# Two of the four modulation sums of VectorE's first stage are made by GpSimd in the attention rows

## The chip, the cores and the metric

The kernel runs on one core of a Trainium2 chip. The time is device microseconds (us) of one execution; three runs of the kernel before gave 1465.92, 1469.74 and 1473.85, so the median is 1469.74 us. The trace is that of one further execution, which took 1472.32 us, of which 1470.3 us lie between its first and its last instruction (its span).

The engines are called PE (TensorE: matrix products and transposes), DVE (VectorE), ACT (ScalarE), POOL (GpSimd) and SP (SyncE, which issues nearly all DMAs). Each engine runs its own instruction list in order and waits on semaphores.

## The reference

One layer of a decoder over 1024 positions of width 1024, all float32:

```
c_act = silu(c)
mod = c_act @ w_mod + b_mod                  # 6 vectors of 1024: sh1, sc1, g1, sh2, sc2, g2
h = rmsnorm(x) * (1 + sc1) + sh1
q, k, v (8 heads), dsa_q, kv_lat, idx_q, idx_k, idx_w = split(h @ w_in)
A: stick-breaking attention, 8 heads x 64: weight = sigmoid(z) * prod(1 - sigmoid(z) of later keys)
B: sparse attention, 8 heads x 64: an indexer scores the keys, each query keeps its top 256
x = x + g1 * (concat(rmsnorm(A), rmsnorm(B)) @ w_o)
x = x + g2 * swiglu(rmsnorm(x) * (1 + sc2) + sh2)
out = rmsnorm(x) * (1 + sc_f) + sh_f         # sh_f, sc_f from c_act and w_mod_final
```

The change concerns `c_act @ w_mod` for the columns of g1 and of sh2, sc2 and g2. The column range from 2048 on is cut into eight pieces of 512 columns: pieces 0 and 1 are g1, 2 and 3 are sh2, 4 and 5 are sc2, 6 and 7 are g2.

## The kernel before

Products in float32 are made of two rounded parts, high and low, so every weight and every activation is split: ACT writes the high part, POOL or DVE subtracts it to get the low part.

The work goes in one long program per engine, with phases that follow each other without a barrier until the output projection:

- Phase 0 (`phase0`): x is normalised and transposed, sh1 and sc1 are made, and DVE writes the high and low halves of h in 16 steps. After each of the 16 steps DVE makes one modulation step (`modulation_step`, lines 430 to 441).
- Phase 1 (`phase1`): the projection. The first five column blocks of w_in are done at the start: two of index queries, then block 2 (index key and weights), then blocks 3 and 4 (the latent), written out by hand. PE then makes index scores of 24 (row block, index head) units (lines 698 and 699), ACT takes their ReLU, DVE sums them (lines 737 and 740), and DVE and ACT look for the 256th largest score of each query by 31 rounds of counting, while PE goes on with the other column blocks (line 105). DVE ends the phase by writing the selection into `score`.
- Attention (`attention`): 128 rows, 64 of group A and 64 of group B; a row is one 128-query block of one head, in the order of the heads, and in each head from the widest block (1024 keys) to the narrowest (128). So rows 8h to 8h+7 belong to head h. A planner gives every transposed block a PSUM bank. In a row r of group A, PE makes the logits (two rows ahead), ACT two sigmoids, DVE a scan over the row (`stick_left`, line 1189), POOL the product of the two (`a_rows`, line 1162); PE then transposes the products of four rows together (line 1314) and multiplies them by v (line 1330). The scan of row r waits for the product of row r-2, ACT's sigmoid of row r for the product of row r-3, and PE's transposes of a group of four rows for the product of the group's last row. Rows 0 to 3 of a head are its upper group, rows 4 to 7 its lower group.
- After that the output projection, the feed-forward part and the last norm, which the change does not touch.

A modulation step takes 128 of the 1024 rows of w_mod for 512 columns, multiplies each partition's row by its element of c_act and adds the result to an accumulator of 128x512. PE sums over the partitions later, in the output projection. Eight steps make one piece. In phase 0 and at the start of phase 1 a step is one DVE instruction (line 439; the first of a piece line 436). In the attention rows a step is two POOL instructions (product, line 1148, and sum, line 1152; the first of a piece only line 1148), placed in POOL's list right after the row's product:

```
return range(NMOD * (r - 1) // (NR - 4), NMOD * r // (NR - 4)) if 1 <= r <= NR - 4 else ()
```

`NMOD` is the number of those steps, `NR` is 128. `MODB` says how many pieces DVE makes; the other 8 - MODB are POOL's.

SP loads w_mod for DVE in parts of 1 MB (line 485, two parts to a piece, into the space that `score` takes later); part n waits until part n-2 has been used. These loads stand in SP's list between loads of w_in and the stacking of index queries and keys (`stack_q`, `double_k`, lines 463 and 470). For POOL SP loads 0.25 MB a step (line 1032), spread over the heads, where load n waits for the product of step n-2.

In phase 1 POOL's list at the place in question is: low part of w_in block 3, low half of index queries 1 (`proj_lo`, line 625), low part of block 4 (`win_lo`, line 413), low half of the index key (`proj_lo`). `double_k` waits for the last of these, and SP's load of block 5 of w_in (line 396) stands behind it. ACT's list has the high part of block 5 (line 404) ahead of the first ReLU of the scores.

Of the kernel before, what the change touches and what calls it, by code (L numbers as in the profile page):

```python
# [52 lines left out]
R_BMOD, R_N1, R_N2, R_KV, R_SBG, R_DG, R_C, R_BF, R_FG = 0, 48, 56, 64, 66, 70, 74, 82, 98  # L53
NROWS = R_FG + KD

MODB = 4


def soff(i):
# [242 lines left out]
def phase1(nc, k, g, A, scr, before, load_first_head):  # L302

    with ExitStack() as ctx:
# [71 lines left out]
        m01 = k.sem("first_blocks")  # L376
        fwl = k.sems("wmod_early_loaded", 2)
        fmd = k.sem("mod_early_step")
        NF = 2 * 4

        w_in = A["w_in"][0].rearrange("(t p) n -> p t n", p=P)

# [7 lines left out]
        def load_weights(sp, i, n):  # L390

            if n >= 2:
                sp.wait_ge(wlo, i + (n - 1))
            c = fixed[n] if n < N1 else P * (n - N1)
            src = w_in[:, :, bass.ds(i * P + c, P)] if n >= N1 else w_in[:, :, c:c + width(n)]
            sp.dma_start(raw[:, n % 2, :, 0:width(n)], src).then_inc(raw_loaded[n % 2], 16)
# [33 lines left out]
        def modulation_step(dve, m):  # L430
            n, x = m // 4, m % 4
            c, t = n // 2, 4 * (n % 2) + x
            if x == 0:
                dve.wait_ge(fwl[n % 2], 16 * (n // 2 + 1))
            if t == 0:
                ins = dve.tensor_scalar(g.macc[c], fw[:, n % 2, x], g.csil[:, 0:1], None, ALU.mult)
            else:
                dve.wait_ge(fmd, m)
                ins = dve.scalar_tensor_tensor(out=g.macc[c], in0=fw[:, n % 2, x], scalar=g.csil[:, t:t + 1],
                                               in1=g.macc[c], op0=ALU.mult, op1=ALU.add)  # L440
            ins.then_inc(fmd, 1)
# [15 lines left out]
        def sync(sp):  # L457
            def stack_q(n):

                for part, ready, top in ((evh, hi, 0), (evl, lo, HD)):  # L460
                    sp.wait_ge(ready, n + 1)
                    for j in range(2):
                        sp.dma_start(qis[top:top + HD, 2 * n + j, :].bitcast(F32),
                                     part[HD * j:HD * j + HD, n % 2].bitcast(F32)).then_inc(spill[n % 2], 16)

            def double_k():
                for part, ready, dst in ((evh, hi, kih), (evl, lo, kil)):
                    sp.wait_ge(ready, T_IKW + 1)
                    for top in (0, HD):
                        sp.dma_start(dst[top:top + HD].bitcast(F32), part[0:HD, 0].bitcast(F32)).then_inc(spill[0], 16)  # L470

            def store(i, n):

                for x, (part, ready) in enumerate(((evh, hi), (evl, lo))):
                    sp.wait_ge(ready, i + (n + 1))
                    sp.dma_start(scr[bass.ds(i + (n - N1), 1), x].rearrange("a p n -> (a p) n"),
                                 part[:, n % 2].bitcast(F32)).then_inc(spill[n % 2], 16)

            def load_mod(n):

                if n >= 2:
                    sp.wait_ge(fmd, 4 * (n - 1))
                c = 2 * D + HALF * (n // 2)
                src = A["w_mod"][0].rearrange("(t p) n -> p t n", p=P)
                sp.dma_start(fw[:, n % 2], src[:, 4 * (n % 2):4 * (n % 2) + 4, c:c + HALF]).then_inc(fwl[n % 2], 16)

            load_mod(0)
            load_mod(1)
            load_weights(sp, 0, 2)
            load_weights(sp, 0, 3)  # L490
            for n in range(2, 7):
                load_mod(n)
            stack_q(0)
            load_weights(sp, 0, 4)
            load_mod(7)
            stack_q(1)
            double_k()
            for n in range(5, N1 + 3):
                load_weights(sp, 0, n)
            sp.dma_start(wkr[:, :, 0:HD], A["w_uk"][0].rearrange("(t p) n -> p t n", p=P)).then_inc(kvw, 16)  # L500
            sp.dma_start(wkr[:, :, HD:P], A["w_uv"][0].rearrange("(t p) n -> p t n", p=P)).then_inc(kvw, 16)
            with sp.Fori(0, NL - 4, 2) as i:
                for j in range(2):
                    load_weights(sp, i, N1 + 3 + j)
                    store(i, N1 + j)
            load_weights(sp, NL - 4, N1 + 3)
            for j in range(2):
                store(NL - 4, N1 + j)
            sp.wait_ge(kvp, 1)
            sp.wait_ge(spill[1], base_spill[1] + 32 * 5)  # L510
            load_first_head(sp)
            for j in range(2):
                store(NL - 2, N1 + j)
            sp.wait_ge(kdl, 1)
            sp.dma_start(g.kdl[HD:P].bitcast(F32), g.kdl[0:HD].bitcast(F32)).then_inc(kdup, 16)
            for s in range(2):
                sp.wait_ge(spill[s], base_spill[s] + 16 * NL)
# [98 lines left out]
        def gpsimd(pool):  # L616
# [18 lines left out]

            pool.wait_ge(fmd, 4 * NF)
            for i in range(2):
# [90 lines left out]
        def vector(dve):  # L728
            for m in range(2 * KD, 4 * NF):
                modulation_step(dve, m)  # L730
            dve.wait_ge(fmd, 4 * NF)
            for u, (i, h) in enumerate(units):
# [87 lines left out]
            for i in range(2, NT):  # L820
# [12 lines left out]
                                              op0=ALU.mult, op1=ALU.min))  # L833

        p = Programs(sync, scalar, gpsimd, tensor, vector)
        p.proj, p.full, p.kdh, p.kdup, p.NALL, p.vdc = proj, full, kdh, kdup, N1 + NL, vdc
        p.modulation_step = modulation_step
# [49 lines left out]
def attention(nc, k, g, A, scr, p1, base):  # L887
# [104 lines left out]

    NMOD = KD * (8 - MODB)

# [31 lines left out]
    def sync(sp):  # L1026
        def load_mod(n):
            if n >= 2:
                sp.wait_ge(mpr, n - 1)
            col = 2 * D + HALF * (MODB + n // KD)  # L1030
            t = n % KD
# [104 lines left out]
    def gpsimd(pool):  # L1136
# [6 lines left out]
        def modulate(n):  # L1143
            c, t = MODB + n // KD, n % KD
            pool.wait_ge(wml[n % 2], 16 * (n // 2 + 1))
            if added:
                pool.wait_ge(mad, added)
            pool.tensor_tensor(prod[:] if t else g.macc[c], wm[:, n % 2],
                               g.csil[:, t:t + 1].to_broadcast([P, HALF]), ALU.mult).then_inc(mpr, 1)
            if t:  # L1150
                pool.wait_ge(mpr, n + 1)
                pool.tensor_tensor(g.macc[c], g.macc[c], prod[:], ALU.add).then_inc(mad, 1)
            return 1 if t else 0
# [194 lines left out]
def phase4(nc, ctx, k, g, A, modf, then):  # L1348
# [41 lines left out]
    fmo = k.sem("mod_final_stored")  # L1390
    NF, FY = 4 * KD, 8

# [3 lines left out]
    def final_steps(n):  # L1396
        return range(NF * n // FY, NF * (n + 1) // FY) if n < FY else ()

# [10 lines left out]
    def sync(sp):  # L1409
# [16 lines left out]
        for n in range(NY):  # L1426
            for f in final_steps(n):
                load_final(f)
            if n == FY:
                sp.wait_ge(fmd, NF)  # L1430
                sp.dma_start(modf[:, half(3)], fa[:]).then_inc(fmo, 16)
# [1090 lines left out]
def emit(nc, A, out):  # L2522
    with ExitStack() as ctx:
# [15 lines left out]
        with ExitStack() as co:  # L2539
# [5 lines left out]
            with ExitStack() as c03:  # L2545
# [14 lines left out]
                with ExitStack() as c01:  # L2560
                    g.hTh = sbuf(nc, c01, "hTh", [P, KD, SEQ], F32R)
                    g.hTl = sbuf(nc, c01, "hTl", [P, KD, SEQ], F32R)
                    g.dist = c01.enter_context(nc.sbuf_tensor("dist", [P, SEQ], F32, side="right"))
                    g.tneg_f = c01.enter_context(nc.sbuf_tensor("tneg_f", [P, P], F32, side="right"))
                    then = Names()
                    p0 = phase0(nc, k, g, A, base, then)
                    p1 = phase1(nc, k, g, A, scr, p0, lambda sp: pa.load_head(sp, 0))
                    then.modulation_step = p1.modulation_step
                    then.first_loads, then.first_highs = p1.first_loads, p1.first_highs
                    then.first_lows, then.first_products = p1.first_lows, p1.first_products  # L2570
# [104 lines left out]
```

## Time and profile before

| what | us |
|---|---|
| median of three runs (lowest, highest) | 1469.74 (1465.92, 1473.85) |
| profiled execution, its own time | 1472.32 |
| span of the profiled execution | 1470.3 |
| PE busy | 1346.0 (92%) |
| DVE busy | 1023.6 (70%) |
| POOL busy | 691.0 (47%) |
| ACT busy | 675.8 (46%) |
| phase 1, from the first scores to the end of the selection (about) | 113 to 357 |
| rows of group A (about) | 357 to 520 |
| rows of group B (about) | 520 to 680 |

Busy times are added over the span; an engine that waits is not busy. A timeline row gives start, duration, engine, line, operation, what it writes and reads, shape and how many instructions of the kind follow each other; in square brackets stands how long the engine was idle before it, and what ended that idle time.

### The profile page before, as it was taken

To read this page: it belongs to the slowest core of one execution; us is meant where nothing else is said; L and a number is where in the kernel's file an instruction comes from. 1 tells how busy PE (TensorE), PEld (TensorE's weight loads), DVE (VectorE), ACT (ScalarE), POOL (GpSimd) and SP (SyncE) were. 2 spreads that over 40 slices of the span, in tenths; PEclk is the share of its full clock that TensorE was granted. 3 is DMA by queue.
4 is the path that set the end of the run, shared out by engine and by line. 5 is a ranking of instruction groups with operands and counts; after the bars stand their busy time and mean duration, and the time that the engine had idled before them with its cause. 6 is when DMAs were issued, how large, how long until landed. Compare 5 with 4: busy or idle time off the path is not lost.

```text
span 1470.3 us, 18478 instructions
## 1 busy us (share of the span) xinstructions
PE 1346.0 (92%) x6181; PEld 1070.2 (73%) x6181; DVE 1023.6 (70%) x1476; ACT 675.8 (46%) x1132; POOL 691.0 (47%) x606
## 2 busy tenths in 40 slices
PE   1788999995999999997998899999999999999997
PEld 1556888884666666665886678888888888887885
DVE  4858669999676755455475997666666666478787
ACT  4425577753677655555213833333233334254332
POOL 1253354465677743231001245555555556577552
PEclk9798799997999999999899999999999999999999
DMA  8680134446554232211663235444444446879432
GB/s 336 199 217 19 58 117 136 133 148 188 144 144 129 53 99 72 58 37 45 241 212 104 88 138 187 150 150 149 154 150 161 153 157 214 326 298 329 156 114 115
DMA packets 124266, 223.34 MB, mean 152 GB/s; under 512 B 9323, under 2 KB 52437, under 8 KB 123925
## 3 DMA queue, kind: packets, MB, share of 16 engines
q1 hardware_dynamic: 124180, 222.27, 45.8%
q8 instruction: 46, 0.75, 0.2%
q14 instruction: 40, 0.32, 0.1%
HBM read 160.90 MB, written 57.93 MB: 149 GB/s over the span
## 4 chain that ended last, share of the span: by engine, by line
PE 41%; DVE 7%; issue 2%; DMA 1%; ACT 1%; POOL 0%; DVEq 0%; POOLq 0%; ACTq 0%
PE ps_out L2165 25%; PE ps_out L2191 12%; PE ps_out L1502 2%; PE ps_out L1518 1%; DVE mod_acc_final L1585 1%; DMA scr_mod_final<-mod_acc_final 1%; DVE y_full L1606 1%; DVE wgu_lo L2272 0%; ACT square_junk L2083 0%; DVE x L2427 0%; DVE y_gated L1618 0%; DVE down_part L2425 0%; DVE h_sum_t L2239 0%; DVE h_t_full L2239 0%; DVE x L2449 0%
## 5 line engine op out<-in xcount | busy, mean ns | idle before, releaser
L2099 POOL TENSOR_TENSOR dn_lo<-dn_raw,dn_hi 128x512 fp32r<-128x512 f32 x77 | 126.5, 1660 | 67.5 <-ACT dn_hi L2005 67.4
L1862 POOL TENSOR_TENSOR wgu_lo<-wgu_raw,wgu_hi 128x512 fp32r<-128x512 f32 x66 | 97.3, 1481 | 128.2 <-ACT wgu_hi L1854 128.2
L1854 ACT ACTIVATE wgu_hi<-wgu_sum 128x512 fp32r<-128x512 f32 x88 | 55.2, 632 | 199.0 <-DVE wgu_sum L2255 80.0
L2165 PE MATMUL ps_out<-h_b_t_hi,wgu_hi 128*128 128x512 f32 x352 | 137.9, 392 | 6.6 <-DVE h_b_t_lo L2243 2.6
L2165 PE MATMUL ps_out<-h_b_t_hi,wgu_lo 128*128 128x512 f32 x352 | 137.7, 391 | 0.0
L2165 PE MATMUL ps_out<-h_b_t_lo,wgu_hi 128*128 128x512 f32 x352 | 137.6, 391 | 0.0
L2005 ACT ACTIVATE dn_hi<-dn_raw 128x1024 fp32r<-128x1024 f32 x77 | 81.2, 1062 | 114.4 <-PE ps_out L2191 58.0
L413 POOL TENSOR_TENSOR win_lo<-win_raw,win_hi 128x256 fp32r<-128x256 f32 (+1 forms) x84 | 63.3, 784 | 138.8 <-ACT win_hi L404 138.8
L2191 PE MATMUL ps_out<-dn_hi 128*128 128x512 f32 x308 | 120.2, 390 | 0.0
L2191 PE MATMUL ps_out<-dn_hi,dn_lo 128*128 128x512 f32 x308 | 119.8, 389 | 0.0
L2191 PE MATMUL ps_out<-dn_lo,dn_hi 128*128 128x512 f32 x308 | 119.8, 389 | 0.0
L2323 DVE TENSOR_TENSOR dn_lo<-dn_raw,dn_hi 128x512 fp32r<-128x512 f32 x77 | 84.6, 1131 | 44.7 <-ACT dn_hi L2005 44.7
L748 DVE TENSOR_SCALAR_CACHE_REDUCE cmp_junk<-score,thr 128x768 uint8<-128x768 f32 (+3 forms) x96 | 103.8, 1131 | 1.1
L1162 POOL TENSOR_TENSOR a_rows<-beta,stick_left 128x1024 f32<-128x1024 f32 (+3 forms) x64 | 76.6, 1205 | 46.4 <-DVE stick_left L1189 26.7
L105 PE MATMUL ps_proj<-hTh,win_hi 128*128 128x512 f32 (+1 forms) x304 | 95.9, 397 | 2.8 <-POOL win_lo L413 2.8
L1862 POOL TENSOR_TENSOR wgu_lo<-wgu_sum,wgu_hi 128x512 fp32r<-128x512 f32 x40 | 60.7, 1519 | 76.2 <-ACT wgu_hi L1854 76.2
L105 PE MATMUL ps_proj<-hTl,win_hi 128*128 128x512 f32 (+1 forms) x304 | 95.0, 394 | 0.0
L105 PE MATMUL ps_proj<-hTh,win_lo 128*128 128x512 f32 (+1 forms) x304 | 94.8, 393 | 0.0
L1189 DVE TENSOR_TENSOR_SCAN stick_left<-ps_z,scan_zero 128x1024 f32<-128x1024 f32 (+3 forms) x64 | 85.6, 1347 | 10.2 <-POOL a_rows L1162 7.7
L2165 PEld LDWEIGHTS ps_out<-h_b_t_hi,wgu_hi 128*128 128x128 f32 x352 | 66.5, 189 | 21.6 <-issue 5.2
L560 ACT ACTIVATE cmp_junk<-score,thr 128x384 int8<-128x384 f32 (+2 forms) x93 | 66.0, 711 | 32.6 <-DVE thr L772 32.5
L2165 PEld LDWEIGHTS ps_out<-h_b_t_lo,wgu_hi 128*128 128x128 f32 x352 | 66.4, 189 | 13.8
(320 smaller groups left out, 3606.9 us busy)
## 6 DMA issues: line engine op xcount, KB each, us to landing
scr_act_sums<-act_sums SPq DMA_DIRECT2D x11, 1792.0 KB, 7.0
dn_raw<-scr_act_sums SPq DMA_DIRECT2D x77, 256.0 KB, 5.4
wgu_raw<-in_w_gate_dram SPq DMA_DIRECT2D x11, 1024.0 KB, 5.5
wgu_raw<-in_w_up_dram SPq DMA_DIRECT2D x11, 1024.0 KB, 5.5
wd_sums<-in_w_down_dram SPq DMA_DIRECT2D x11, 1024.0 KB, 5.0
scr_wd_sums<-wd_sums SPq DMA_DIRECT2D x11, 1024.0 KB, 4.1
dn_raw<-scr_wd_sums SPq DMA_DIRECT2D x44, 256.0 KB, 7.1
win_raw<-in_w_in_dram SPq DMA_DIRECT2D x20, 512.0 KB, 4.4
```

The source lines that it names most:

```text
L105: last = pe.matmul(ps[:, s], w[:, t, :], x[:, t, s], start=(t == 0 and w is wh and x is xh), stop=(t == KD - 1 and w is wl))
L413: last = pool.tensor_tensor(wl[:, n % 2, t:t + 2, 0:w], raw[:, n % 2, t:t + 2, 0:w], wh[:, n % 2, t:t + 2, 0:w].bitcast(F32), ALU.subtract)
L560: last = act.activation(junk[:, w].bitcast(mybir.dt.int8), g.score[:, w], ACT.Sign, scale=-1.0, bias=thr[:, c:c + 1].bitcast(F32), accum_o ...
L748: last = dve.tensor_scalar(junk[:, w], g.score[:, w], at(i - 2), None, op, ALU.add, accum_out=cnt[:, i - 2:i - 1])
L1162: pool.tensor_tensor(a[gr % 2][:, rows[r][1] % 4, 0:w], bt[:, r % NB, 0:w], pb[:, r % NPB, SEQ - w + 1:SEQ + 1], ALU.mult).then_inc(mul, 1)
L1189: dve.tensor_tensor_scan(pb[:, r % NPB, SEQ - w:SEQ][:, ::-1], z[:, r % NZ, 0:w][:, ::-1], zero[:].to_broadcast([P, w]), 1.0, ALU.mult, AL ...
L1862: pool.tensor_tensor(sl[slot(m, x)][:], src, sh[slot(m, x)][:].bitcast(F32), ALU.subtract).then_inc(wlp, 1)
L2005: act.activation(bh[q % NSLOT][:], braw[entry(q)][:], ACT.Copy).then_inc(dhi, 1)
L2099: pool.tensor_tensor(bl[q % NSLOT][:, 1], braw[entry(q)][:, 1], bh[q % NSLOT][:, 1].bitcast(F32), ALU.subtract).then_inc(dlw, 1)
L2165: last = pe.matmul(bank(m, b), a[s][:, t], h[x][t // 2][:, t % 2], start=(fresh and t == 0 and a is sh and h is hh), stop=(t == 3 and a is ...
L2191: last = pe.matmul(ps[:, y], a[s][:, 0, P * b:P * b + P], w[s][:, 1], start=(fresh and q % NPR == 0 and a is bh and w is bh), stop=(q % NP ...
L2323: dve.tensor_tensor(bl[q % NSLOT][:, 0], braw[entry(q)][:, 0], bh[q % NSLOT][:, 0].bitcast(F32), ALU.subtract).then_inc(dla, 1)
```

## The change

```diff
-MODB = 4
+MODB = 2
@@ phase1
-        NF = 2 * 4
+        NF = 2 * MODB
@@ phase1, sync
             load_mod(1)
             load_weights(sp, 0, 2)
             load_weights(sp, 0, 3)
-            for n in range(2, 7):
+            for n in range(2, NF):
                 load_mod(n)
             stack_q(0)
             load_weights(sp, 0, 4)
-            load_mod(7)
             stack_q(1)
             double_k()
```

The pieces 2 and 3 (the vector sh2) go from DVE to POOL. DVE keeps the 16 steps of phase 0 and has none at the start of phase 1; SP has four loads of 1 MB less there. POOL has 48 steps in the attention rows in place of 32. They are spread over the rows by the same formula, so that all of them change their rows: in group A there are now 24 steps in place of 16, three in a head where there were two (in head 3 four where there were three).

DVE's list at the end of phase 0 (`hTl` is the last low half of h, `score` the first index score), before:

```order
L290 CAST hTh<-hfull 128x512
L292 TENSOR_TENSOR hTl<-hfull,hTh 128x512
L439 SCALAR_TENSOR_TENSOR mod_acc_early<-score,csil,mod_acc_early 128x512
L436 TENSOR_SCALAR mod_acc_early<-score,csil 128x512
L439 SCALAR_TENSOR_TENSOR mod_acc_early<-score,csil,mod_acc_early 128x512 x7
L436 TENSOR_SCALAR mod_acc_early<-score,csil 128x512
L439 SCALAR_TENSOR_TENSOR mod_acc_early<-score,csil,mod_acc_early 128x512 x7
L737 TENSOR_SCALAR score<-relu,wtok 128x384
L740 SCALAR_TENSOR_TENSOR score<-relu,wtok,score 128x384 x3
```

and now:

```order
L290 CAST hTh<-hfull 128x512
L292 TENSOR_TENSOR hTl<-hfull,hTh 128x512
L439 SCALAR_TENSOR_TENSOR mod_acc_early<-score,csil,mod_acc_early 128x512
L736 TENSOR_SCALAR score<-relu,wtok 128x384
L739 SCALAR_TENSOR_TENSOR score<-relu,wtok,score 128x384 x3
```

The 16 instructions between phase 0 and the first score are gone (lines behind the edit have numbers smaller by one).

POOL's list in head 6 of group A (rows 48 to 55, one `a_rows` each, from 1024 to 128 wide), before:

```order
L1162 TENSOR_TENSOR a_rows_61<-beta,stick_left 128x1024
L1162 TENSOR_TENSOR a_rows_61<-beta,stick_left 128x896
L1162 TENSOR_TENSOR a_rows_61<-beta,stick_left 128x768
L1162 TENSOR_TENSOR a_rows_61<-beta,stick_left 128x640
L1148 TENSOR_TENSOR mod_prod_c<-wmod_c,csil 128x512
L1152 TENSOR_TENSOR mod_acc_late<-mod_acc_late,mod_prod_c 128x512
L1162 TENSOR_TENSOR a_rows_62<-beta,stick_left 128x512
L1162 TENSOR_TENSOR a_rows_62<-beta,stick_left 128x384
L1162 TENSOR_TENSOR a_rows_62<-beta,stick_left 128x256
L1162 TENSOR_TENSOR a_rows_62<-beta,stick_left 128x128
L1148 TENSOR_TENSOR mod_prod_c<-wmod_c,csil 128x512
L1152 TENSOR_TENSOR mod_acc_late<-mod_acc_late,mod_prod_c 128x512
```

and now, to its narrowest row:

```order
L1161 TENSOR_TENSOR a_rows_61<-beta,stick_left 128x1024
L1161 TENSOR_TENSOR a_rows_61<-beta,stick_left 128x896
L1161 TENSOR_TENSOR a_rows_61<-beta,stick_left 128x768
L1147 TENSOR_TENSOR mod_prod_c<-wmod_c,csil 128x512
L1151 TENSOR_TENSOR mod_acc_late<-mod_acc_late,mod_prod_c 128x512
L1161 TENSOR_TENSOR a_rows_61<-beta,stick_left 128x640
L1161 TENSOR_TENSOR a_rows_62<-beta,stick_left 128x512
L1147 TENSOR_TENSOR mod_prod_c<-wmod_c,csil 128x512
L1151 TENSOR_TENSOR mod_acc_late<-mod_acc_late,mod_prod_c 128x512
L1161 TENSOR_TENSOR a_rows_62<-beta,stick_left 128x384
L1161 TENSOR_TENSOR a_rows_62<-beta,stick_left 128x256
L1161 TENSOR_TENSOR a_rows_62<-beta,stick_left 128x128
```

The step that stood behind the 640-wide row stands ahead of it now, another stands behind the 512-wide row, and the one at the head's end stays. In the other heads the steps stand behind these rows of the head (0 is the 1024-wide one; "s" is the first step of a piece, one instruction): before head 0: 4s; heads 1 and 2: 0, 4; head 3: 0, 4, 7; head 4: 3s, 7; heads 5 and 6: 3, 7; head 7: 3, 6. Now head 0: 3s, 6; heads 1 and 2: 0, 3, 5; head 3: 0s, 2, 5, 7; head 4: 2, 5, 7; head 5: 2, 4s, 7; head 6: 2, 4, 7; head 7: 1, 4, 6. POOL's own other work in the heads stays where it was: a low half of the output (line 1172) at row 7 of heads 2, 4 and 6 and row 1 of heads 3, 5 and 7, and a sum of squares (line 1178) at row 7 of heads 4 and 6 and row 3 of heads 5 and 7.

## Rows read from the trace of the kernel before

**Rows 1.** The page's head: span of the profiled execution.
```profile
span 1470.3 us, 18478 instructions
```
**Rows 2.** The timeline of DVE at the end of the early modulation steps.
```profile
96.09 4.67 DVE L439 SCALAR_TENSOR_TENSOR mod_acc_early<-score,csil,mod_acc_early 128x512 f32<-128x512 f32 x4 [5.71 <-DMA score<-in_w_mod_dram]
```
**Rows 3.** The timeline of POOL: subtractions beside those steps, and one later alone.
```profile
95.33 3.73 POOL L413 TENSOR_TENSOR win_lo<-win_raw,win_hi 128x256 fp32r<-128x256 f32 x4 [2.28 <-ACT win_hi L404]
99.02 3.72 POOL L625 TENSOR_TENSOR proj_lo<-proj_full,proj_hi 68x256 fp32r<-68x256 f32 x4
...
162.63 2.79 POOL L413 TENSOR_TENSOR win_lo<-win_raw,win_hi 128x256 fp32r<-128x256 f32 x4 [7.32 <-ACT win_hi L404]
```
**Rows 4.** The timeline of SP's DMA issues: the next blocks of w_in.
```profile
103.91 10.18 SPq L396 DMA_DIRECT2D win_raw<-in_w_in_dram  x3
```
**Rows 5.** The timeline of ACT ahead of the first index score.
```profile
109.79 1.06 ACT L404 ACTIVATE win_hi<-win_raw 128x1024 fp32r<-128x1024 f32 x1 [3.95 <-DMA win_raw<-in_w_in_dram]
```
**Rows 6.** Busy time by stretch, phase 1 (stretch, its length, PE, PEld, DVE, ACT, POOL, PE's clock).
```profile
139.00:300.00 161.00, 160.24 (x715) 134.41 (x714) 131.42 (x284) 108.11 (x228) 72.89 (x101) 0.95 0.32 105
```
**Rows 7.** The timeline of DVE: scans of group A.
```profile
357.01 4.20 DVE L1189 TENSOR_TENSOR_SCAN stick_left<-ps_z,scan_zero 128x1024 f32<-128x1024 f32 x2
...
375.51 2.28 DVE L1189 TENSOR_TENSOR_SCAN stick_left<-ps_z,scan_zero 128x1024 f32<-128x1024 f32 x1
...
477.24 2.29 DVE L1189 TENSOR_TENSOR_SCAN stick_left<-ps_z,scan_zero 128x1024 f32<-128x1024 f32 x1
```
**Rows 8.** Instructions of the early accumulator on DVE: count, ns min/median/max, first and last start.
```profile
L439 DVE SCALAR_TENSOR_TENSOR mod_acc_early<-score,csil,mod_acc_early x28: 744/750/1231, 51.6 to 99.6; 128x512 f32<-128x512 f32 x28
```
**Rows 9.** The same for POOL's two lines in group A.
```profile
L1148 POOL TENSOR_TENSOR mod_prod_c<-wmod_c,csil x14: 1039/1040/1046, 380.8 to 516.7; 128x512 f32<-128x512 f32 x14
...
L1152 POOL TENSOR_TENSOR mod_acc_late<-mod_acc_late,mod_prod_c x14: 1272/1286/1302, 381.9 to 517.9; 128x512 f32<-128x512 f32 x14
```
**Rows 10.** Busy time by stretch, heads 5 and 6 (columns as in Rows 6).
```profile
459.70:480.30 20.60, 18.27 (x94) 12.34 (x93) 14.43 (x17) 13.37 (x24) 16.61 (x14) 1.00 0.58 162
480.30:500.90 20.60, 19.41 (x110) 14.36 (x109) 14.72 (x17) 15.56 (x27) 16.59 (x14) 1.00 0.19 52
```
**Rows 11.** The timeline of POOL in head 6.
```profile
486.98 1.55 POOL L1162 TENSOR_TENSOR a_rows<-beta,stick_left 128x768 f32<-128x768 f32 x1 [2.71 <-DVE stick_left L1189]
488.83 1.32 POOL L1162 TENSOR_TENSOR a_rows<-beta,stick_left 128x640 f32<-128x640 f32 x1 [0.30 <-DVE stick_left L1189]
490.11 1.04 POOL L1148 TENSOR_TENSOR mod_prod_c<-wmod_c,csil 128x512 f32<-128x512 f32 x1
...
492.47 2.60 POOL L1162 TENSOR_TENSOR a_rows<-beta,stick_left 128x512 f32<-128x512 f32 x3
```
**Rows 12.** The timeline of PE: first transposes of an upper group, heads 3, 5 and 6.
```profile
429.31 0.63 PE L1314 MATMUL ps_at<-ident,a_rows 128*128 128x128 f32 x4 [0.77 <-POOL a_rows L1162]
...
469.57 0.63 PE L1314 MATMUL ps_at<-ident,a_rows 128*128 128x128 f32 x4 [0.38 <-POOL a_rows L1162]
...
491.10 0.60 PE L1314 MATMUL ps_at<-ident,a_rows 128*128 128x128 f32 x4
```
**Rows 13.** The timeline of POOL in heads 3 and 5.
```profile
426.35 4.04 POOL L1162 TENSOR_TENSOR a_rows<-beta,stick_left 128x768 f32<-128x768 f32 x3
...
466.26 1.54 POOL L1162 TENSOR_TENSOR a_rows<-beta,stick_left 128x768 f32<-128x768 f32 x1 [1.32 <-DVE stick_left L1189]
...
473.00 2.59 POOL L1162 TENSOR_TENSOR a_rows<-beta,stick_left 128x512 f32<-128x512 f32 x3
```
**Rows 14.** The timeline of DVE in heads 3 and 5: a scan, and one that waits.
```profile
423.78 1.74 DVE L1189 TENSOR_TENSOR_SCAN stick_left<-ps_z,scan_zero 128x768 f32<-128x768 f32 x1
...
474.19 0.69 DVE L1189 TENSOR_TENSOR_SCAN stick_left<-ps_z,scan_zero 128x256 f32<-128x256 f32 x1 [2.23 <-POOL a_rows L1162]
```
**Rows 15.** The timeline of PE behind that wait in head 5, lower group.
```profile
475.52 0.66 PE L1314 MATMUL ps_z<-ident,a_rows 128*128 128x128 f32 x4 [0.69 <-DVE aT L1208]
```
**Rows 16.** The timeline of POOL in group B.
```profile
573.62 1.29 POOL L1172 TENSOR_TENSOR o_dT_lo<-o_full,o_dT_hi 128x512 fp32r<-128x512 f32 x1 [15.08 <-ACT o_dT_hi L1126]
```

## The prediction

> **What bounds the kernel now.** I read the page's engine table first: PE is busy 92% of the span of 1470.3 us [rows 1], but not alike everywhere, so the question is what each of the two stages that the change touches waits for. Next came the timelines of DVE and POOL around the steps that go, the timelines of SP and ACT behind them, and at last, head by head, the timelines of POOL and PE in group A. The reader is to see three things.
>
> First, the start of phase 1 is bound neither by PE nor by DVE's modulation steps as such. ACT sits idle for 3.95 us until block 5 of w_in lands, at 109.79 [rows 5]; the first ReLU of the index scores stands behind that in ACT's list, and the scores, the search for the 256th largest and the selection follow from it. When DVE has written the selection, its first scan of the attention rows follows at 357.01 with no idle time before it [rows 7]. What brings that load forward moves the scans forward.
>
> Second, block 5's load stands in SP's list behind the doubling of the index key, which waits for POOL's low half of the index key. That ends at 99.02 + 3.72 = 102.74 [rows 3], and the load is issued 1.17 us later, at 103.91 [rows 4].
>
> Third, in heads 3 to 7 of group A PE is the busiest engine: 18.27 and 19.41 of 20.6 us in heads 5 and 6, while POOL has 16.6 [rows 10]. But POOL decides when PE gets an upper group: PE's first transposes in heads 3 and 5 waited 0.77 and 0.38 us for POOL's product, those of head 6 waited for nothing [rows 12].
>
> **The steps that go.** Sixteen DVE instructions leave the start of phase 1: 14 sums of 0.75 us alone [rows 8] and 2 shorter first products; a good 10 us when undisturbed, more beside POOL. That is not the gain. DVE has no other work between phase 0 and the first score, so nearly all of it lies in idle time. What counts is what they do to POOL. The last four sums ran from 96.09 to 100.76, 1.17 us each [rows 2], beside two subtractions of POOL, whose eight instructions took 3.73 and 3.72 us; the same subtraction with DVE idle took 2.79 [rows 3]. So both engines slowed each other, and without the sums POOL ends 0.94 + 0.93 = 1.9 us earlier. SP's load, ACT's high half and the first ReLU follow one to one: **-1.9 us**. What is late next is the same chain, only earlier; PE had nothing to do there. Bounds: 0 if the load lands no earlier, and the 3.95 us that ACT waits [rows 5] if the load also lands sooner than it did. I take 1.9, since it is measured on the instructions themselves. The four 1 MB loads that SP loses are hidden: their readers are the sums that go, and the load of block 4 was not late, since its high half waited for PE's product.
>
> A rule bears on this. The Trainium skill, "SBUF — State Buffer", section "Who interferes with whom", says that a DVE instruction with two SBUF inputs and a GpSimd instruction that reads SBUF exclude each other, and that the loser is fully blocked. The rows show less than that: both ran on, at 1.17 for 0.75 us and 3.73 for 2.79 [rows 2, 3]. By the rule the four sums would hold POOL for 4 x 0.75 = 3.0 us, and the change would come out 1.1 us better than by the rows.
>
> **The steps that come, group B.** Eight more POOL steps lie in rows 64 to 127. There POOL idles 15.08 us at a time until ACT has written the high half of an output [rows 16]; a step is 1.04 + 1.286 us [rows 9]. That idle time hides them: 0. Bound: if the cover were gone, 8 x 2.36 = 18.9 us. SP issues their loads at least eight rows ahead, so no step waits for its data.
>
> **The steps that come, group A.** Here stand 24 steps for 16, one in each first step of a piece without a sum: 8 x 2.36 - 1.28 = **17.6 us** more on POOL, with 2.36 the time from the step's start to the next product, 492.47 - 490.11 [rows 11]. What of it reaches the end depends on the row that the step stands behind. PE's transposes of an upper group wait for the 640-wide product, so a step behind the 768-wide row is ahead of something PE wants, and one behind the 640- or 512-wide row is not. The lag from product to PE I read in head 3: 426.35 + 1.54 + 1.32 = 429.21 for the two products, PE at 429.31, so 0.10 us [rows 11 to 13].
>
> Head 6: the 768-wide product starts at 486.98 and takes 1.55; with the step behind it the 640-wide one ends at 486.98 + 1.55 + 2.36 + 1.32 = 492.21, and PE starts at 492.31 instead of 491.10: +1.21 [rows 11, 12]. It is not the whole 2.36, because the product was ready 0.95 us before PE came. Head 4 repeats head 6's rows, its step moves from behind row 3 to behind row 2 too: +1.21. Head 5: 466.26 + 1.54 + 2.36 + 1.32 + 0.10 = 471.58 instead of 469.57: +2.01 [rows 12, 13]. There the old step behind row 3 made the 512-wide product late (473.00), behind which a scan waited 2.23 us and PE 0.69 us [rows 13 to 15]; that stall goes, so +2.01 - 0.69 = +1.32. Head 3: the step is new; the 768-wide scan ends at 423.78 + 1.74 = 425.52 [rows 14], and from there 1.54 + 2.36 + 1.32 + 0.10 gives 430.84 instead of 429.31: +1.53 [rows 12]. In heads 0 to 2 the new steps stand behind rows 3 and 5 or later, ahead of no upper group: 0. In head 7 one comes two rows ahead of the group's end and a stall in the lower group goes: taken as 0. Since PE has under 2.5 us to spare in such a head [rows 10], I let each delay through whole. Sum 1.53 + 1.21 + 1.32 + 1.21 = **+5.3 us**. Bounds: -0.7 if only the stall of head 5 goes, +17.6 if every added microsecond lands on the path. I take 5.3, as it follows the waits.
>
> The scans beside the steps do not slow: a 1024-wide one took 2.28 and 2.29 us, POOL being idle at the first and busy at the second [rows 7].
>
> On the price of a step: the Trainium skill, "GPSIMD Engine Reference", section "8. Key points", speaks against the change, with DVE about twice as fast at elementwise work. By that a sum of 0.75 would be 1.5 us on POOL, and the 17.6 us only some 12; the rows have 2.36, three times DVE's, because POOL's step is two instructions, so the rows decide.
>
> **Sum.** -1.9 + 5.3 = +3.4 us against the profiled execution's 1472.32, so 1475.7; that execution lies 2.6 above the median, to which I add the same: 1469.74 + 3.4 = **1473.1 us**.
>
> **Rivals.** *The steps stay hidden.* For it: POOL is idle 4 us in each of heads 5 and 6 [rows 10], and the 0.95 us of room in head 6 shows that lists can absorb a step. Against it: heads 3 and 5 had no room. Then only the head start is left: 1469.74 - 1.9 = 1467.8. Chance 0.20.
>
> *POOL becomes the bound of group A, slower.* The place is the chain scan, product, scan: the scan of row r waits for the product of row r-2, so a late product holds DVE, then the next product, and PE's dense list never catches up. For it: the 2.23 us wait in head 5 [rows 14] came from one step. It decides from the point where POOL's 16.6 us and one more step, 18.97, meet the waits between its products. Whole price: 17.6 - 1.9 = +15.7, 1485.4; more likely half to whole, +8 to +16. Chance 0.18.
>
> *The early gain is larger.* PE's granted clock is 0.95 on average from 139 to 300 [rows 6], so at two levels (1.2 and 2.4 GHz) a tenth of those 161 us runs at the lower. If a shorter idle time before the scores changed that, up to 161 x 0.05 = 8 us would come back, 1469.74 - 8 = 1461.7 without late cost. Nothing shows that the stretch depends on the 1.9 us. Chance 0.08.
>
> **How the numbers follow.** The forecast has 0.54. A measurement of this kernel tells a change from none at about 0.5%, 7.3 us, that is outside 1462.4 to 1477.1. Faster: the clock rival, 0.08. Slower: the POOL-bound rival, 0.18, and 0.04 of the forecast's upper tail, 0.22. The rest, 0.70, is no change. The range goes from 1465 (the hidden case and some of the clock's) to 1483 (most of the POOL-bound case).
>
> **What would show it.** In the new profile POOL's two subtractions before 102 take 2.8 us each, block 5's load is issued near 102.0 and the first scan starts near 355.1. PE's first transposes of the upper groups of heads 3 to 6 wait for POOL; the steps from first scan to first row of group B stretch by some 5 us. The forecast is wrong if the first scan has not moved by about 2 us, if those transposes do not wait, or if scans in all heads wait for POOL.

## The result and the profile after

| | runs | median, us | ratio to before, 95% interval |
|---|---|---|---|
| before | 13 | 1471.31 | |
| after | 13 | 1475.42 | 1.0026 [1.0014, 1.0038] |

By the ratio in the table the change makes the kernel 0.26% slower, 3.8 us of 1471.3, with an interval of 2.1 to 5.6 (the two medians differ by 4.1); the forecast was +3.4. It is a small loss that 13 runs of each can tell from nothing. The profiled execution of after took 1479.40 us and lies 4 us above its median, so stages are compared below, not spans. Its span is 7.4 us longer than that of before; 5.4 of them are there when group B's first row sum is copied (at 547.51, before at 542.15), and the other 2.0 come behind group B, in parts that the change does not touch.

The start of phase 1 after the change, first POOL, then SP, then ACT [rows 3 to 5]:

```profile
96.25 2.81 POOL L413 TENSOR_TENSOR win_lo<-win_raw,win_hi 128x256 fp32r<-128x256 f32 x4 [5.66 <-ACT win_hi L404]
99.02 2.82 POOL L624 TENSOR_TENSOR proj_lo<-proj_full,proj_hi 68x256 fp32r<-68x256 f32 x4
...
103.02 10.15 SPq L396 DMA_DIRECT2D win_raw<-in_w_in_dram  x3
...
108.86 1.06 ACT L404 ACTIVATE win_hi<-win_raw 128x1024 fp32r<-128x1024 f32 x1 [2.15 <-DMA win_raw<-in_w_in_dram]
```

This execution comes to POOL's first subtraction 0.92 us later than the one before did (96.25 against 95.33), yet issues block 5's load 0.89 us earlier. Counted from that subtraction the load moved from 8.58 to 6.77 us: 1.81 us won, the two subtractions being 2.8 us long as foreseen.

Then group A. PE's first transposes of the upper group, heads 3 to 6, after [rows 12]; the bracket is PE's idle time and what ended it:

```profile
428.54 0.63 PE L1313 MATMUL ps_at<-ident,a_rows 128*128 128x128 f32 x4 [2.37 <-POOL a_rows L1161]
450.36 0.63 PE L1313 MATMUL ps_at<-ident,a_rows 128*128 128x128 f32 x4 [1.05 <-POOL a_rows L1161]
472.04 1.08 PE L1313 MATMUL ps_at<-ident,a_rows 128*128 128x128 f32 x4 [2.38 <-POOL a_rows L1161]
496.81 0.63 PE L1313 MATMUL ps_at<-ident,a_rows 128*128 128x128 f32 x4 [1.05 <-POOL a_rows L1161]
```

All four wait for POOL's product now, the first and the third 2.4 us, which were 0.77 and 0.38 before. The third differs: its four transposes took 1.08 us in place of 0.63. Busy time of heads 3 to 6, each from its first scan to the next head's, before and then after (stretch, its length, PE, PEld, DVE, ACT, POOL, PE's granted clock):

```profile
415.77:435.84 20.07, 18.03 (x94) 12.38 (x93) 14.31 (x17) 13.84 (x24) 16.40 (x15) 1.00 0.57 154
435.84:456.43 20.59, 19.40 (x110) 14.36 (x109) 14.62 (x17) 15.73 (x27) 13.47 (x12) 1.00 0.47 115
456.43:477.24 20.81, 18.48 (x96) 12.55 (x94) 14.39 (x17) 13.55 (x24) 18.24 (x16) 1.00 0.61 166
477.24:497.75 20.51, 19.32 (x109) 14.27 (x108) 14.72 (x16) 14.99 (x27) 15.07 (x14) 1.00 0.28 71
```
```profile
413.54:435.07 21.53, 17.89 (x93) 12.24 (x93) 14.21 (x16) 14.68 (x25) 18.68 (x17) 1.00 0.64 177
435.07:456.90 21.83, 19.59 (x110) 14.27 (x109) 14.63 (x18) 15.28 (x26) 16.33 (x15) 1.00 0.44 110
456.90:481.52 24.62, 20.97 (x94) 15.15 (x93) 14.41 (x17) 14.38 (x24) 20.96 (x18) 0.86 0.61 165
481.52:503.34 21.82, 19.58 (x110) 14.27 (x109) 14.72 (x17) 15.04 (x26) 15.37 (x14) 1.00 0.34 83
```

The heads got longer by 1.46, 1.24, 3.81 and 1.31 us, 7.8 in all. In head 5 PE's granted clock is 0.86: part of the head ran at the lower of its two levels (1.2 and 2.4 GHz). The transposes show where, on PE after the wait:

```profile
474.84 1.06 PE L1313 MATMUL ps_at<-ident,a_rows 128*128 128x128 f32 x4
475.69 1.06 PE L1313 MATMUL ps_z<-ident,a_rows 128*128 128x128 f32 x4
...
480.08 0.60 PE L1313 MATMUL ps_z<-ident,a_rows 128*128 128x128 f32 x4
```

1.06 us for four up to 475.69, 0.60 at 480.08. The other heads changed little: head 0 by +0.05, head 1 by +0.64, head 2 by -0.49, head 7 to group B's first output by -0.24.

### The profile page after: what moved, and what is told of

It is laid out like the page before. It is cut to its first block, busy times and chain, and to the rows that moved or that the text cites. A ratio compares the mean times of both kernels' runs of the same rounds, so it can differ in the third digit from the quotient of the medians.

```text
span 1477.7 us, 18517 instructions
## 1 busy us (share of the span) xinstructions
PE 1350.4 (91%) x6181; PEld 1074.6 (73%) x6181; DVE 1008.9 (68%) x1460; ACT 676.0 (46%) x1132; POOL 718.5 (49%) x636
## 4 chain that ended last, share of the span: by engine, by line
PE 42%; DVE 6%; issue 2%; DMA 1%; ACT 1%; POOL 0%; DVEq 0%; POOLq 0%; SPq 0%; ACTq 0%
PE ps_out L2164 26%; PE ps_out L2190 12%; PE ps_out L1501 2%; PE ps_out L1517 1%; DVE mod_acc_final L1584 1%; DMA scr_mod_final<-mod_acc_final 1%; DVE y_full L1605 1%; ACT square_junk L2082 0%; DVE x L2426 0%; DVE y_gated L1617 0%; DVE down_part L2424 0%; DVE wgu_lo L2271 0%; DVE h_sum_t L2238 0%; DVE h_t_full L2238 0%; PE ps_out L1533 0%
## 5 line engine op out<-in xcount | busy, mean ns | idle before, releaser
L2164 PEld LDWEIGHTS ps_out<-h_b_t_hi,wgu_hi 128*128 128x128 f32 x352 | 66.5, 189 | 21.5 <-issue 5.2
```

Of the source, the lines that this page charges most:

```text
L2164: last = pe.matmul(bank(m, b), a[s][:, t], h[x][t // 2][:, t % 2], start=(fresh and t == 0 and a is sh and h is hh), stop=(t == 3 and a is ...
```

## The experiments

**The early half alone.** `MODB` stays 4, but phase 1 has only the loads and sums of pieces 0 and 1 (the loop of the loads is cut as in the change, not shown here). The vector sh2 is left out: the sums of g1 are read in its place.

```diff
-        NF = 2 * 4
+        NF = 2 * 2
-            g.macc = [early[:, c] for c in range(4)]
+            g.macc = [early[:, c % 2] for c in range(4)]
```

> Only the first half of the change: DVE's 16 sums and their four loads are gone from the start of phase 1, and POOL keeps the 32 steps of before in their rows. The vector sh2 is left out (the sums of g1 are read in its place). Theory (the four sums slow POOL's subtractions, and the head start goes through): 1.9 us faster than before, ratio 0.9987; POOL's subtractions before 102 us take 2.8 us, the first scan starts near 354 to 355, group A is as long as before. Rival (most of it is the 4 MB of loads and the clock, so the gain is larger): 3.5 us or more, ratio under 0.9977. Rival (nothing comes through): ratio 1.000.

Measured: 0.9983 [0.9969, 0.9996], 2.5 us faster. The first scan starts at 353.1, heads 3 to 6 have the lengths of before (20.10, 20.58, 20.80, 20.51). The head start is real; with an interval of 0.6 to 4.6 us its size fits 1.9 as well as 3.5.

**The late half alone.** Before with `MODB = 2` for the attention rows only.

```diff
-MODB = 4
+MODB = 2
...
         NF = 2 * 4
```

> Only the second half: DVE keeps its 16 sums at the start of phase 1, and POOL has the 48 steps of the changed kernel in the same rows (sh2 is made twice). Theory (a step behind the 768-wide row delays PE's next group): 5.3 to 8 us slower than before, ratio 1.0036 to 1.0054, all of it in heads 3 to 6: head 3 +1.5, head 4 +1.2, head 6 +1.3, and head 5 +1.3 by the wait alone. If the drop of PE's granted clock in head 5 of the changed kernel comes from the 2.4 us wait it shows again, and head 5 costs 3.8; if it was chance, head 5 costs 1.3 and its clock stays at 1.00. Rival (POOL's added work as such): 10 us or more, spread over all heads of both groups.

Measured: 1.0047 [1.0029, 1.0066], 6.9 us slower (4.3 to 9.7). With the 2.5 us gained by the other half that makes +4.4, against +3.8 for the whole change; the intervals are wider than the difference. PE in heads 3 and 5, and these two heads:

```profile
430.50 1.04 PE L1314 MATMUL ps_at<-ident,a_rows 128*128 128x128 f32 x4 [2.37 <-POOL a_rows L1162]
...
475.65 1.09 PE L1314 MATMUL ps_at<-ident,a_rows 128*128 128x128 f32 x4 [2.37 <-POOL a_rows L1162]
```
```profile
415.50:438.68 23.18, 19.55 (x94) 13.92 (x93) 14.33 (x16) 14.75 (x25) 19.78 (x17) 0.93 0.64 181
...
460.51:485.10 24.59, 20.95 (x94) 15.16 (x93) 14.41 (x18) 14.38 (x24) 20.96 (x18) 0.86 0.59 167
```

The low clock behind the 2.4 us wait comes again in head 5, and here in head 3 too, where after had none: head 3 costs 3.11 with it and 1.46 without.

**The sums delayed, nothing taken away.**

```diff
             for m in range(2 * KD, 4 * NF):
+                if m == 4 * NF - 4:
+                    dve.wait_ge(lo, T_IKW + 1)
                 modulation_step(dve, m)
```

> The kernel before with nothing taken away: DVE's last four early sums wait until POOL has written the low half of the index key, so they run in DVE's idle time behind it. Theory (it is those four sums beside POOL's two subtractions that cost the head start): the whole head start of the changed kernel comes without the change, 1.9 us faster than before, ratio 0.9987; POOL's two subtractions take 2.8 us each, the load of block 5 is issued 1.8 us earlier against POOL's first of them. Rival (it is the loads that are gone, or DVE's absence as a whole): no gain, ratio 1.000.

Measured: 0.9986 [0.9975, 0.9996], 2.1 us faster. POOL and SP:

```profile
94.28 2.81 POOL L413 TENSOR_TENSOR win_lo<-win_raw,win_hi 128x256 fp32r<-128x256 f32 x4 [0.73 <-ACT win_hi L404]
97.05 2.82 POOL L625 TENSOR_TENSOR proj_lo<-proj_full,proj_hi 68x256 fp32r<-68x256 f32 x4
...
101.05 2.14 SPq L396 DMA_DIRECT2D win_raw<-in_w_in_dram  x2
```

Subtraction to load again 6.77 us, with all 16 sums and all loads in place. So what costs the head start is the four sums beside POOL, and four instructions held back for some microseconds give a gain of the same size, as far as the intervals can tell (0.6 to 3.7 us here), without moving any work.

**The added steps in group B.** After with a list of rows for the steps: the 16 of before in group A, 32 in group B. `mods_by`, which groups SP's loads, counts the same list. In this run and those that follow, the list takes the place of the formula; where a cut shows a list with a minus, it is the one that the formula gives, and `...` marks rows left out.

```diff
-        return range(NMOD * (r - 1) // (NR - 4), NMOD * r // (NR - 4)) if 1 <= r <= NR - 4 else ()
+        return [n for n, at in enumerate(STEP_ROWS) if at == r]
```

> The changed kernel with other rows for POOL's steps: the 16 rows of before in group A, and 32 steps in group B (every second row) in place of 24. Theory (only steps behind the 768-wide row of a head cost, and group B hides them): the late cost is gone, the head start is left, 1.9 us faster than before, ratio 0.9987, and PE's first transposes of an upper group wait at most 0.8 us. Rival (each added step costs wherever it stands): about as the changed kernel, ratio 1.0026.

Measured: 0.9987 [0.9976, 0.9998]. The late cost is gone: heads 3 to 6 are as long as before (20.09, 20.58, 20.81, 20.49), and PE's first transposes of their upper groups wait 0.80 us at most.

**The rows moved, no work added.** Before, with rows 35, 43, 51, 59 of the list changed to 34, 42, 50, 58.

```diff
-STEP_ROWS = [..., 35, 39, 43, 47, 51, 55, 59, 62, ...]
+STEP_ROWS = [..., 34, 39, 42, 47, 50, 55, 58, 62, ...]
```

> The kernel before with its 32 steps and its 16 early sums; only in heads 4 to 7 POOL's step behind the 640-wide row (row 3) stands one row earlier, behind the 768-wide row. No work is added. Theory (the row decides, not the amount): head 4 nearly nothing (its step there is a single instruction), heads 5 and 6 +1.3 and +1.2 by the wait, head 7 about +1.2, together some 3.7 us slower, ratio 1.0025, and up to 2.5 us more for each head in which PE's wait grows to 2.4 us and the granted clock falls behind it. Rival (the amount of POOL's work decides): ratio 1.000.

Measured: 1.0042 [1.0028, 1.0057], 6.2 us slower. PE in heads 5, 6 and 7, and the stretches of head 5 and from head 7 on:

```profile
467.90 0.63 PE L1315 MATMUL ps_at<-ident,a_rows 128*128 128x128 f32 x4 [2.37 <-POOL a_rows L1163]
489.72 0.63 PE L1315 MATMUL ps_at<-ident,a_rows 128*128 128x128 f32 x4 [1.04 <-POOL a_rows L1163]
511.39 1.09 PE L1315 MATMUL ps_at<-ident,a_rows 128*128 128x128 f32 x4 [2.37 <-POOL a_rows L1163]
```
```profile
452.77:474.43 21.66, 18.04 (x94) 12.39 (x93) 14.20 (x17) 14.23 (x24) 19.29 (x17) 1.00 0.51 143
...
496.25:539.78 43.53, 38.77 (x184) 26.26 (x182) 24.82 (x42) 24.40 (x48) 25.25 (x22) 0.96 0.27 80
```

Four steps one row earlier, with an interval of 4.1 to 8.4 us, cost as much as the change's whole late half was forecast to. Head 5 has the same wait as after, but the full clock, and is 0.85 us longer than before, not 3.81: the 94 products and transposes recorded in it kept PE busy for 18.04 us, where the same number in after took 20.97. (After has one POOL step more in this head, behind the 512-wide row; head 6, which has such a step more in after too, is 21.82 us long in both kernels.) Head 4, whose moved step is a single instruction, did not get longer (20.58). Head 7 met the low clock.

**The amount kept, the rows moved.** After, with the 24 steps of group A kept in their heads, but in heads 3 to 7 none between the 896-wide and the 640-wide product.

```diff
-STEP_ROWS = [..., 24, 26, 29, 31, 34, 37, 39, 42, 44, 47, 50, 52, 55, 57, 60, 62, ...]
+STEP_ROWS = [..., 24, 28, 29, 31, 36, 37, 39, 44, 45, 47, 52, 53, 55, 60, 61, 62, ...]
```

> The changed kernel, its 24 steps of group A kept in the same heads, but none of heads 3 to 7 stands between the 896-wide row and the end of the 640-wide one: they stand behind rows 0, 4, 5, 6 or 7 (in head 3 and nowhere else one stands behind row 4 that stood behind row 2, and so on). Theory (the row decides): the late cost goes though POOL has the same work, and with the head start it is 1 to 3 us faster than before, ratio 0.998 to 0.9995; PE's waits for POOL ahead of an upper group are under 0.8 us. Rival (the amount decides): as the changed kernel, ratio 1.0026.

Measured: 0.9980 [0.9965, 0.9995], 2.9 us faster than before and, by the two ratios to before, 6.8 faster than after, with the same POOL work. Heads 3 to 7 are within 0.4 us of before (20.15, 20.33, 20.45, 20.69, 40.95). PE in heads 3, 5 and 7:

```profile
422.64 0.63 PE L1314 MATMUL ps_at<-ident,a_rows 128*128 128x128 f32 x4 [0.38 <-POOL a_rows L1162]
463.06 0.63 PE L1314 MATMUL ps_at<-ident,a_rows 128*128 128x128 f32 x4 [0.55 <-POOL a_rows L1162]
504.20 0.63 PE L1314 MATMUL ps_at<-ident,a_rows 128*128 128x128 f32 x4 [0.55 <-POOL a_rows L1162]
```

**One step back by one row.** After, with head 5's step behind the 640-wide row (42 to 43).

```diff
-STEP_ROWS = [..., 39, 42, 44, ...]
+STEP_ROWS = [..., 39, 43, 44, ...]
```

> The changed kernel with one step moved by one row: in head 5 it stands behind the 640-wide row again. Theory (the 2.38 us wait of PE there lets the granted clock fall): the clock of head 5 is 1.00 again, the head is 20.8 to 21.5 us long in place of 24.6, so 3 to 4 us faster than the changed kernel, ratio to before about 1.000. Rival (the low clock of head 5 is chance and belongs to the place in the program): the head shows a clock under 0.9 without the wait, and only 1.3 us are won, ratio 1.0017.

Measured: 1.0007 [0.9994, 1.0020], by the ratios 2.8 us under after; the two intervals overlap, so the run times alone would not carry this, and the trace is the better witness. PE's waits in heads 3 and 5, and the heads:

```profile
423.83 0.63 PE L1314 MATMUL ps_at<-ident,a_rows 128*128 128x128 f32 x4 [2.37 <-POOL a_rows L1162]
...
466.94 0.63 PE L1314 MATMUL ps_at<-ident,a_rows 128*128 128x128 f32 x4 [0.38 <-POOL a_rows L1162]
```
```profile
408.84:431.97 23.13, 19.50 (x93) 13.66 (x93) 14.33 (x17) 14.69 (x25) 19.68 (x17) 0.93 0.54 153
...
453.80:475.48 21.68, 19.34 (x97) 12.93 (x96) 14.48 (x17) 13.67 (x24) 19.86 (x18) 1.00 0.53 152
```

Without the wait head 5 has the full clock and is 2.94 us shorter than in after. It is still 0.87 us longer than before and above the 21.5 that was expected: with steps behind the 640- and the 512-wide row, one row later was not free here. Head 3, whose wait stayed, met the low clock here, 1.5 us behind the wait (its transposes take 0.63 us at 423.83 and 0.98 at 425.29).

**The better rows and the delayed sums.** Before with the sums delayed and all 32 steps in group B.

```diff
-STEP_ROWS = [4, 8, 12, ..., 121, 124]
+STEP_ROWS = [66, 68, 70, 72, ..., 121, 123, 124]
+                if m == 4 * NF - 4:
+                    dve.wait_ge(lo, T_IKW + 1)
```

> No modulation sum is moved to POOL (VectorE makes four pieces as before), but the last four early sums wait for the low half of the index key, and all 32 of POOL's steps stand in the rows of group B, none in group A. Theory: the head start of 1.9 to 3 us, and in group A the waits on POOL in heads 3, 5 and 7 (0.77, 0.38 and 0.38) and the two stalls of 0.69 and 0.81 us behind them go: 3 us, together 5 to 6 us faster than before, ratio 0.996. Rival (group A is set by PE and the chain of scans, POOL's steps of before cost nothing there): only the head start, ratio 0.9985.

> The same rows for POOL's steps and the last four early sums delayed, again, on the chip of the run beside it. Theory (the two gains add): about 2 us faster than the kernel beside it, ratio to before 0.996 to 0.997. Rival (the head start is worth nothing once group A is empty): as the kernel beside it.

Measured: 0.9961 [0.9948, 0.9973], and 0.9945 [0.9929, 0.9962] the second time.

**Those rows alone**, the sums where they were, twice.

> The kernel before, its 16 early sums where they were; only POOL's 32 steps all stand in the rows of group B. It tells what POOL's steps of before cost in group A. Theory: the heads of group A together are 2.9 us shorter, as in the kernel with delayed sums and the same rows, so ratio 0.998. Rival (that kernel's gain is more than the sum, through the earlier start): under 1 us, ratio 0.9995.

> The same kernel as in the run with POOL's 32 steps in group B, again, since its gain was more than twice what its heads show. If the heads are all there is (2.4 us without head 0): ratio 0.9975 to 0.999. If emptying group A of steps gains elsewhere too: 0.995 again.

Measured: 0.9951 [0.9936, 0.9966], then 0.9972 [0.9959, 0.9985]. In the first trace the heads of group A show 2.4 us less without head 0 (19.68, 20.58, 19.68, 20.58, 19.66, 20.58 for heads 1 to 6, and 40.06 for head 7, which was 40.94); 1.15 of them are in head 5, whose two steps before stood behind the 640-wide and the last row; head 6, with the same two rows, shows none. The runs show 4 to 7: the interval of the second, 2.2 to 6.0 us, holds 2.4, that of the first, 5.0 to 9.4, does not, so whether the rows give more than their heads show stays open. Whether the two gains add stays open too: measured side by side, the kernel with delayed sums is 4.0 us ahead (1463.81 against 1467.80), but in the first two measurements, made apart, the rows alone have the lower ratio.

**The change with all 48 steps in group B.**

```diff
+STEP_ROWS = [66, 67, 68, 69, 71, 72, 73, 74, 76, ..., 123, 124]
```

> The changed kernel's 48 POOL steps, all in group B (three in four rows), none in group A. Theory (group B hides steps wherever they stand): the head start and the empty group A, 5 to 6 us faster than before, ratio 0.996, and group B as long as in the kernel before. Rival (group B has room for two steps a head but not for six, 14 of its 20 us): group B gets longer by 1 us a head or more, 3 us slower than before or worse, ratio 1.002 or above.

Measured: 0.9937 [0.9924, 0.9950], from five runs of it. Group B did not stretch. ACT's first and twelfth copy of a row sum there, of before, after and this kernel:

```profile
542.15 0.59 ACT L1121 ACTIVATE rsum_spread<-ps_at 64x512 f32<-64x512 f32 x1 [3.52 <-PE ps_at L1337]
...
651.13 0.59 ACT L1121 ACTIVATE rsum_spread<-ps_at 64x512 f32<-64x512 f32 x1 [1.16 <-PE ps_at L1337]
```
```profile
547.51 0.59 ACT L1120 ACTIVATE rsum_spread<-ps_at 64x512 f32<-64x512 f32 x1 [3.52 <-PE ps_at L1336]
...
656.50 0.59 ACT L1120 ACTIVATE rsum_spread<-ps_at 64x512 f32<-64x512 f32 x1 [1.16 <-PE ps_at L1336]
```
```profile
535.12 0.59 ACT L1121 ACTIVATE rsum_spread<-ps_at 64x512 f32<-64x512 f32 x1 [3.52 <-PE ps_at L1337]
...
644.10 0.59 ACT L1121 ACTIVATE rsum_spread<-ps_at 64x512 f32<-64x512 f32 x1 [1.16 <-PE ps_at L1337]
```

108.98, 108.99 and 108.98 us, with 16, 24 and 48 of POOL's steps in group B; to the sixteenth and last copy it is 144.47, 144.48 and 144.50. This kernel and the one with delayed sums and the same stage for POOL's steps beat both before and after; they were not measured side by side and their intervals overlap, so which is ahead is open.

## Why the prediction was right, and where it was not

*The early term, -1.9:* right. From POOL's subtraction to block 5's load 1.81 us were won, in after and again where the same sums were only delayed, which was worth 2.1 us [0.6, 3.7]; the 3.0 us that the prediction set beside its 1.9 were not seen. The four loads that went had no part that the runs can tell. The first scan started at 354.58, 2.4 us earlier and near the forecast 355.1, but that alone would prove little: in kernels with the four sums in place it started anywhere from 353.4 to 357.9.

*Group B, 0:* right in its size, and the repetition of 108.98 us shows it. The sentence beside it, that no step waits for its data, was wrong. POOL's waits for loads in the stretch from 520 to 690, before (total, times, longest):

```profile
POOL mod_prod_c L1148 <- DMA wmod_c<-in_w_mod_dram: 25.0, 4, 12.4
```

POOL did wait for data there, in after as well (24.0 us, 4 times, the longest 10.8), and it cost nothing, since no engine waited for POOL there once group A's last scan was done.

*Group A, +5.3:* the mechanism was right, one size was not. The forecast and the measured lengthening: head 3 +1.53 and +1.46, head 4 +1.21 and +1.24, head 6 +1.21 and +1.31; heads 0 to 2 and 7 taken as 0, together -0.04. The failing term is head 5, +1.32 forecast and +3.81 measured. The product came at the right time (PE's wait grew from 0.38 to 2.38 us, where the sum of durations has 2.01 more), but behind the wait PE ran at the lower clock level for some microseconds. With the same wait and the full clock, in the kernel with only the rows moved, head 5 cost 0.85 (the edges of the heads move a little; heads 5 and 6 together cost 2.16 there, where the prediction has 2.53). I had weighed the clock only as a possible gain in phase 1, and none of the rivals had it as a price of the wait. That rival, *the early gain is larger*, did not come: PE's granted clock in the stretch from 138 to 299 is 0.96 in after against 0.95 [rows 6].

*The rival "POOL becomes the bound":* refuted by the two kernels that separate amount from place. Four moved steps with no added work cost 6.2 us; eight added steps in other rows of the same heads cost nothing that the runs can tell. *"The steps stay hidden"* was wrong for the rows chosen and right for those rows.

*The total* came out near the forecast partly by luck. In the profiled execution group A cost 7.8 us in place of 5.3, and group B's first row sum came 5.4 us later, not 3.4; the median of 13 executions is nearer to the forecast than this trace. The late half alone measured 6.9 us, with an interval that holds 5.3. That an execution pays more or less as the clock falls in it or not would explain this, and the heads with the same wait at either clock fit it; it is not shown, since each kernel here has one or two traces, and the executions of before spread over 9 us too.

## What to carry to other kernels

What a moved instruction costs is decided by what stands behind it in its new queue. Here a whole step of two instructions directly ahead of the 640-wide product, on which PE's next group waits, made its head 0.9 to 3.8 us longer; with those steps two or more rows later heads 3 to 7 were as long as before within 0.4 us, and in another stage 48 of them were free. The row directly behind the product was not always free: head 5 of before, with a step there and one at its end, was 1.15 us longer than without steps, head 6 with the same rows was not. Before work is moved off an engine to win a head start, look which of its instructions really stand in the way; holding back four of them gave a gain of the same size as taking sixteen away. And price a new wait of a dense PE twice, once as the wait and once as the slower clock that may follow it.

## What the runs showed of the hardware

The 14 traces of this case have 98 heads numbered 1 to 7 (head 0, at a granted clock of 0.61 to 0.67 in every trace, is left out). In seven of them PE waited 2.37 or 2.38 us for POOL: heads 3 and 5 of after and of the kernel with the late half alone, heads 5 and 7 with the rows moved, and head 3 with one step back. In five of these the granted clock of the head's stretch was 0.86 to 0.96; in the two others, with the same wait, 1.00. In all 91 heads without such a wait it was 1.00, though PE had single waits of up to 1.30 us there (in head 6 with one step back). In heads 3 and 5 the drop cost 1.6 to 3.0 us beyond the wait, against the nearest head with the same wait and the full clock (head 3: 23.18 and 23.13 against 21.53; head 5: 24.62 and 24.59 against 21.66). Why two of the seven were spared was not settled.

DVE's sum (128x512, two inputs) and POOL's subtraction (128x256) slowed each other when they ran together: from 0.75 to 1.17 us and from 0.70 to 0.93 on the mean [rows 2, 3, 8].
